# Moving value evictions, zero fills and a weight split between the engines of a two-layer attention trunk (float32, one core)

## What was changed

- The zero fills go from GpSimd (behind its weight split) to VectorE, between the maxima and the reciprocals of B head 7; TensorE's wait for them is gone, since a later VectorE result that TensorE already waits for stands behind them.
- The eviction of the second bank of value pair 4 goes from the end of B head 5 into B head 6: on ScalarE in the same order as before, on VectorE behind the first reciprocal.
- The eviction of the second bank of value pair 5 goes from the end of B head 7 into A head 0: on ScalarE behind the exponentials of block 1, on VectorE between the maxima of blocks 1 and 2.
- In each A head, ScalarE's split of weight chunk 22+u goes from behind the copies of the transposed probabilities to ahead of the next head's query and key copies.
- The small square for the norm's epsilon goes from ScalarE to VectorE, behind the last probabilities of a head.

```diff
@@ a_scores_pe
             if u == 0:
-                pe.wait_ge(S("a_zero"), 4)
                 pe.wait_ge(S("h_plo"), 3 * B_HEADS)
@@ a_probs_dve
-    def a_l0_act(act, u):
-        act.wait_ge(*at_a("e", 8 * u + 8))
-        nc.scalar.activation(col(T_L0, NB), tiny[:, T_L:T_L + 8:2], ACT.Square, scale=EPS ** 0.5).then_inc(S("a_l0"), 1)
+        if c == 2:
+            l0 = tiny[:, T_L:T_L + 8:2]
+            nc.vector.scalar_tensor_tensor(col(T_L0, NB), l0, EPS, l0, ALU.mult, ALU.mult).then_inc(S("a_l0"), 1)
@@
-    def a_zero_pool(pool):
-        pool.wait_ge(S("h_s"), 3 * B_HEADS)
-        pool.wait_ge(S("w_lo"), 14 + B_HEADS - 1)
-        for n, t in enumerate((aqhi, aqlo)):
-            nc.gpsimd.memset(t[64:128, 0, :].bitcast(F32), 0.0).then_inc(S("a_zero"), 1)
-            pool.wait_ge(S("a_zero"), 2 * n + 1)
-            nc.gpsimd.memset(t[0:64, 1, :].bitcast(F32), 0.0).then_inc(S("a_zero"), 1)
-            pool.wait_ge(S("a_zero"), 2 * n + 2)
+    def a_zero_dve(dve):
+        dve.wait_ge(S("h_s"), 3 * B_HEADS)
+        for t in (aqhi, aqlo):
+            nc.vector.memset(t[64:128, 0, :].bitcast(F32), 0.0)
+            nc.vector.memset(t[0:64, 1, :].bitcast(F32), 0.0)
@@ gpsimd, loop over the B heads
-                if u == B_HEADS - 1:
-                    a_zero_pool(pool)
                 lo(14 + u)
@@ scalar, loop over the B heads
             for u in range(B_HEADS):
                 if u in (2, 4):
                     qk_act(act, 1 + u // 2, 1)
+                if u == 6:
+                    va_act(act, 4, 1)
                 if u:
                     b_out_act(act, u - 1)
...
                 if u in (5, 7):
                     va_act(act, 2 + u // 2, 0)
-                    va_act(act, 2 + u // 2, 1)
@@ scalar, loop over the A heads
                 a_exp_act(act, u, 1)
+                if u == 0:
+                    va_act(act, 5, 1)
                 a_exp_act(act, u, 2)
                 a_exp_act(act, u, 3)
                 if u:
                     a_mhi_act(act, u - 1)
-                a_l0_act(act, u)
+                hi_static(act, 22 + u)
                 if u < A_HEADS - 1:
                     a_qk_act(act, u + 1)
                 for c in range(3):
                     a_pt_act(act, u, c)
-                hi_static(act, 22 + u)
@@ vector, loop over the B heads
+                if u == B_HEADS - 1:
+                    a_zero_dve(dve)
                 b_inv_dve(dve, u, 0)
                 if u in (2, 4):
                     qk_dve(dve, 1 + u // 2, 1)
+                if u == 6:
+                    va_dve(dve, 4, 1)
                 for c in range(1, 3):
                     b_inv_dve(dve, u, c)
...
                 if u in (5, 7):
                     va_dve(dve, 2 + u // 2, 0)
-                    va_dve(dve, 2 + u // 2, 1)
@@ vector, loop over the A heads
                 a_max_dve(dve, u, 1)
                 if u:
                     a_omean_dve(dve, u - 1)
+                if u == 0:
+                    va_dve(dve, 5, 1)
                 a_max_dve(dve, u, 2)
```

## What the kernel has to compute

```python
def differential_attention(q1, q2, k1, k2, v, lam, scale):
    def block(lo, hi):
        mask = chunk_causal_mask(lo, hi)
        s1 = jnp.einsum('bqhd,bkhd->bhqk', q1[:, lo:hi], k1[:, :hi]).astype(jnp.float32) * scale
        s2 = jnp.einsum('bqhd,bkhd->bhqk', q2[:, lo:hi], k2[:, :hi]).astype(jnp.float32) * scale
        p = masked_softmax(s1, mask) - lam * masked_softmax(s2, mask)
        return jnp.einsum('bhqk,bkhd->bqhd', p.astype(v.dtype), v[:, :hi])
    return sweep_query_blocks(block, q1.shape[1])

# in diff_mla_mixer
out_a = rms_norm(out_a, a_out_norm) * (1.0 - lam_0)
# out_b = latent_attention(...), the same softmax attention over 8 heads
mixed = jnp.concatenate([out_a, out_b], axis=-1)
return mixed @ w_out
```

## Where the time went without the edit

| what | value |
|---|---|
| time, median of 3 | 1271.26 us (1271.21 to 1273.03) |
| profiled execution | 1271.21 us, span 1269.4 us |
| TensorE busy | 1249.6 us, 98% of the span |
| VectorE / ScalarE / GpSimd busy | 45% / 46% / 42% |
| granted TensorE clock | 1.00 |
| TensorE busy in 130 to 170 us (end of mixer B, first scores of A) | 40.0 of 40 us |
| TensorE busy in 170 to 230 us (mixer A) | 55.9 of 60 us |
| starts of scores of B heads 5, 6, 7 and A head 0 on TensorE | 131.0, 142.8, 154.6, 166.2 us |
| first value product of B head 7 on TensorE | 164.29 us |
| the four zero fills on GpSimd | 157.1 to 159.3 us |

### Profiler output for the unedited kernel

One profiled execution on the slowest core, in us unless ns is written; L12 is line 12 of the kernel. 1 busy time (PEld: TensorE's weight loads), 2 busy tenths in 40 slices (PEclk: granted clock), 3 DMA queues, 4 the chain that ended last, 5 costly groups with the idle time before them and its releaser, 6 DMA issues.

```text
span 1269.4 us, 16946 instructions
## 1 busy us (share of the span) xinstructions
PE 1249.6 (98%) x6308; PEld 1061.9 (84%) x6308; DVE 565.4 (45%) x987; ACT 584.5 (46%) x963; POOL 529.8 (42%) x271
## 2 busy tenths in 40 slices
PE   8999999999999999999989999999999999999999
PEld 7899988788888888888878888887888888888887
DVE  7856577642221022221288888886322210122210
ACT  5767776543332122233278788884433221222320
POOL 4656411365454434446332222223644453344542
PEclk9999999999999999999999999999999999999999
DMA  5221111124233223332221121111332332232331
GB/s 206 88 67 51 51 34 34 46 85 131 99 108 108 67 99 99 104 116 79 67 67 50 50 66 64 52 50 34 116 100 92 106 112 89 83 99 91 116 117 42
DMA packets 29143, 105.84 MB, mean 83 GB/s; under 512 B 3360, under 2 KB 3616, under 8 KB 29088
## 3 DMA queue, kind: packets, MB, share of 16 engines
q1 hardware_dynamic: 28944, 105.07, 25.2%
q10 hardware_dynamic: 144, 0.02, 0.0%
HBM read 102.98 MB, written 2.10 MB: 83 GB/s over the span
## 4 chain that ended last, share of the span: by engine, by line
PE 89%; DVE 7%; issue 2%; ACT 1%; POOL 1%; DMA 0%; POOLq 0%
PE bank L346 23%; PE bank L347 23%; PE bank L350 23%; PE bank L1517 3%; PE bank L1548 2%; PE bank L1464 1%; PE bank L966 1%; PE bank L968 1%; PE bank L970 1%; PE bank L1125 1%; PE bank L1054 1%; PE bank L1074 1%; PE bank L1369 1%; PE bank L372 1%; PE bank L1371 1%
## 5 line engine op out<-in xcount | busy, mean ns | idle before, releaser
L335 POOL TENSOR_TENSOR w_lo<-wraw,w_hi 128x1024 fp32r<-128x1024 f32 (+4 forms) x180 | 455.9, 2534 | 675.8 <-ACT w_hi L323 675.8
L346 PE MATMUL bank<-h_hi,w_hi 128*128 128x512 f32 x896 | 351.0, 392 | 0.1
L347 PE MATMUL bank<-h_lo,w_hi 128*128 128x512 f32 x896 | 349.0, 390 | 0.0
L323 ACT ACTIVATE w_hi<-wraw 128x1024 fp32r<-128x1024 f32 (+4 forms) x180 | 198.3, 1102 | 242.5 <-DVE x L671 125.6
L350 PE MATMUL bank<-h_hi,w_lo 128*128 128x512 f32 x896 | 221.8, 389 | 0.0
L346 PEld LDWEIGHTS bank<-h_hi,w_hi 128*128 128x128 f32 x896 | 168.2, 188 | 36.2 <-issue 1.1
L350 PEld LDWEIGHTS bank<-h_hi,w_lo 128*128 128x128 f32 x896 | 168.2, 188 | 34.9
L347 PEld LDWEIGHTS bank<-h_lo,w_hi 128*128 128x128 f32 x896 | 168.3, 188 | 34.3
L346 PE MATMUL bank<-f_hi,w_hi 128*128 128x512 f32 x352 | 136.9, 389 | 0.0
L347 PE MATMUL bank<-f_lo,w_hi 128*128 128x512 f32 x352 | 136.9, 389 | 0.0
L634 ACT ACTIVATE f_hi<-fa 128x512 f32 (+1 forms) x44 | 27.8, 633 | 217.2 <-DVE fa L660 217.2
(11 more groups left out here) (281 smaller groups left out, 1987.2 us busy)
## 6 DMA issues: line engine op xcount, KB each, us to landing
wraw<-in_w_in SPq DMA_DIRECT2D x120, 512.0 KB, 3.3
wraw<-in_w_down SPq DMA_DIRECT2D x32, 704.0 KB, 4.1
wraw<-in_w_ab SPq DMA_DIRECT2D x20, 512.0 KB, 3.3
x<-in_xt SPq DMA_DIRECT2D x8, 256.0 KB, 5.7
out<-x SPq DMA_DIRECT2D x8, 256.0 KB, 2.0
wraw<-in_w_ab SPq DMA_DIRECT2D x4, 416.0 KB, 5.6
wraw<-in_w_ab SPq DMA_DIRECT2D x2, 384.0 KB, 3.1
wraw<-in_w_ab SPq DMA_DIRECT2D x2, 256.0 KB, 2.8
```

What stands on the lines that cost most here:

```text
L323: nc.scalar.activation(whi[:, s, at:at + width], wraw[:, s, at:at + width], ACT.Copy).then_inc(S("w_hi"), 1)
L335: nc.gpsimd.tensor_tensor(wlo[:, s, at:at + width], wraw[:, s, at:at + width], whi[:, s, at:at + width], ALU.subtract).then_inc(S("w_lo"), 1)
L346: nc.tensor.matmul(out_bank, w, src_hi[kt], start=(kt == 0), stop=False)
L347: nc.tensor.matmul(out_bank, w, src_lo[kt], start=False, stop=False)
```

## A guess before measuring

TensorE was taken to bound mixer B and everything behind mixer A, with a chain across engines in A head 0. Terms 2.15 + 0.7 + 0.1 made about 2.9 us, so 1274.2 us, range 1272.3 to 1276.0.

## Timing with the edit

New time over old: 1.0055, so slower.

| | before | after |
|---|---|---|
| time, median | 1271.27 us (1271.21 to 1273.03) | 1279.0 us (1277.1 to 1279.42) |
| profiled execution | 1271.21 us, span 1269.4 us, clock 1.000 | 1279.58 us, span 1277.8 us, clock 0.997 |

The ratio after to before is 1.0055, interval 1.0041 to 1.0068: slower by 7.7 us in the median. The executions of the kernel after fall into two kinds that must be kept apart: one had a mean granted clock of 1.000 on TensorE (full clock) and took 1277.1 us, the other six had 0.997 to 0.999 and took 1278.6 to 1279.6 us. So about 5.8 us (1277.1 - 1271.3) are stalls, read from that single execution, and about 2 more are clock.

What follows compares the result with a forecast made beforehand.

Steps and rivals of the forecast that it cites:

- The direction, and that nothing is won in mixer B: Mixer B: TensorE has no idle time, so moving the pair 4 eviction pays nothing; chance 0.62 slower by over 0.2%.
- The eviction of the last value bank: A head 0: block 2 maxima 2.9 us later, 0.68 us absorbed by an old wait, transposes about 2.15 us later.
- The fills: Ahead of B head 7's reciprocals: four of about 0.45 us, 1.8 in all; TensorE loses about 0.7 us.
- The earlier split: A heads 1 to 3: ScalarE's query copies 0.9 us later, mostly hidden by VectorE's queue; costs 0.1 us.

## Afterwards

### Why the prediction missed: one hold that was not seen, one fill that was mis-sized, and the clock

The forecast was 2.9 us. Measured are 7.7 us in the median (1271.3 to 1279.0 us), of which 5.8 are seen in the one execution that kept full clock. The main cause is that the change puts three separate delays on TensorE's chain from the last head of mixer B through the first head of mixer A, where every engine waits for the next; TensorE, 98% busy over the span, gets none of it back. By the timelines they are 1.7 us (zero fills), 2.1 us (value eviction) and 1.9 us (a four-column VectorE instruction held behind GpSimd). With 0.3 us in the later heads they make 6.0, against 5.8 measured. In six of seven executions TensorE's clock fell besides, about 2 us more.

- **The direction, and that nothing is won in mixer B: right.** TensorE had no idle time there, so the forecast gave the move of value pair 4 nothing. Keeping only the move of pair 4 and the earlier weight split gave 1271.43 us against 1271.34.

- **The eviction of the last value bank, forecast 2.15 us: right.** It was said that VectorE would wait for ScalarE's half, which stands behind the exponentials of block 1. It idled 2.00 us for it, and the transposes slid by 2.1 us more than the scores. (The forecast's own terms, 2.9 less 0.68 us, make 2.2 and not 2.15.) With that eviction alone put back, full-clock executions took 1275.0 and 1275.1 us against 1277.1.

- **The fills, forecast 0.7 us: mis-sized, 1.7.** The forecast priced a fill at 0.45 us, a little under the 0.485 of the one such row it had, with nothing between them: 1.8 us. They began 0.63 us apart, so the reciprocals came 2.6 us late (157.87 to 160.51), and ScalarE's scaling 2.0 late (158.66 to 160.64), where the forecast had 1.2. Before, the first low part ended only 0.4 us ahead of the products, so the error came through nearly whole. With the fills alone back on GpSimd the first scores of mixer A started at 166.36 instead of 168.01 us. Two kernels that differ in the fills alone, both with the last value eviction in its old place, took 1275.0 and 1275.1 us at full clock with the fills on VectorE, and 1273.25 and 1273.4 on GpSimd. The fills write alternately from partition 64 and partition 0. The Trainium skill, VectorE: DVE Perf Modes, § Two Vector instructions with no wait between them, states as a model that an instruction whose output starts in another group of 32 partitions than the last output starts only when every earlier one has finished. The trace agrees: no two of the four overlap, with 0.15 us from the end of one to the start of the next. Fills that all start in the same partition were not tried.

- **The square on VectorE: the step that was missing.** The forecast put the small square for the norm's epsilon at nothing, without a reason; tiny instructions like it took 0.16 us in the kernel before. In A head 0 it took 2.32 us, and ended within 0.01 us of a GpSimd subtraction that had started while VectorE ran the instruction before it. Behind it stood the residual add that frees TensorE's bank, so TensorE waited 1.41 us more. Two changes meet here: the square, whose inputs both lie in SBUF, and the earlier weight split, which moves GpSimd's subtraction from 3 us behind the probabilities onto their last instruction. Taking away either one ends the hold: with the split put back the same first square took 0.15 us; with the square put back on ScalarE, the subtraction still ran across VectorE's queue, but the add there reads PSUM and one SBUF tile and ran 0.68 us as always. With both kept and fills and eviction put back, the square was held again (2.32 us) and the kernel took 1273.25 and 1273.4 us at full clock, 1.9 to 2.1 more than before. The trace of the kernel before could have warned: a VectorE sum of two SBUF tiles took 2.88 instead of 0.68 us under GpSimd's subtraction at 18.85 us, while a reduction of a single SBUF tile kept its 0.68 us under one at 73.41. The Trainium skill, SBUF — State Buffer, § Who interferes with whom, says that a VectorE instruction with two SBUF inputs contends with a GpSimd instruction that reads SBUF, and that one with a single SBUF input does not; these runs agree on both sides.

- **The earlier split, forecast 0.1 us: it cost nothing by itself.** The later query copies on ScalarE were hidden entirely: with the earlier split and the move of value pair 4 alone, A heads kept 17.41 us. What lengthened the later heads was the square in VectorE's queue: 52.6 us for three heads against 52.3 before, still 52.6 with the split put back but the square kept, and 52.3 with the square put back but the split kept.

- **The clock: not in the forecast.** In the profiled execution TensorE ran at 1.2 GHz instead of 2.4 from about 181.3 to 188.1 us (a 512-column matmul 0.63 us instead of 0.39), and the work from the second half of the output projection to the scores of A head 1 took 7.02 instead of 4.76 us, 2.3 lost. Before it fell, TensorE had been idle in pieces of 0.63, 0.54, 0.56, 0.65 and 1.90 us within 20 us. The fall comes in some executions and not in others, and no single stall decides it: with one of the three delays taken out, most executions of each kernel still fell, and with the hold alone seven of nine did. Over all kernels that have at least one of the three delays the clock fell in 32 of 40 executions, over those with none in 13 of 43 (9 of 33 of the kernel before, 4 of 10 with only the move of pair 4 and the earlier split). So the idle time goes with the fall; that it causes it is likely by these counts but not shown, and why one execution falls and another does not is open. The Trainium skill, TensorE: Matmul & The Clock Gate, § What's actually happening, says that the clock follows how busy the array has been, on a window that runs free of the kernel; that a dip comes in some executions and not in others would fit, but no run here shows the window.

### What to carry to other kernels

Ahead of moving a VectorE instruction, read where each of its operands lies, and lay GpSimd's timeline beside its new place: two SBUF inputs under a running GpSimd instruction can cost what is left of that instruction (2.32 of 2.88 us here), and a four-column instruction is no exception. A trace that has the same pair elsewhere gives the price beforehand. Moving work off one engine pays only if the other has idle time at that very point of the chain; here the eviction had stood where VectorE and ScalarE waited for TensorE anyway, and the fills on a GpSimd that was idle there. Price stalls on a nearly full TensorE above their own length (about 2 us of clock on 5.8 of stalls here), and compare executions at the same granted clock before reading a cause from a median.

### What the runs showed of the hardware that was not expected

- A VectorE instruction of 128x4 with two SBUF inputs was held for 2.32 us until a GpSimd `tensor_tensor` on SBUF ended, in all four profiled kernels that had both in that place. In the kernel before, a sum of two 128x512 SBUF tiles took 2.88 instead of 0.68 us in the same way; a reduction of one SBUF tile was not held.
- The other way round the price was partial: a GpSimd subtraction that started under a running two-SBUF-input VectorE instruction took 2.87 to 2.88 us instead of 2.40 when it overlapped it by 0.65 us, and 2.66 when by 0.41.
- VectorE zero fills of 64x512 float32 that alternate between partitions 64 and 0 start 0.63 us apart at 0.48 us each; the reciprocals behind them, which write from partition 0 as the last fill does, started 0.07 us ahead of that fill's end.
- TensorE fell from full to half clock though none of its waits in the 20 us before was longer than 1.9 us.
